# Attention on one core: VectorE joins the two halves of a unit's output directly after the low part of the probabilities

## The chip, the cores and the metric

The kernel runs on one core of a Trainium2 chip. The metric is the device time of one execution in microseconds (us), the lower the better. The five engines of the core (TensorE or PE, VectorE or DVE, ScalarE or ACT, GpSimd or POOL, and SyncE or SP, which here issues the DMAs) run their own queues in order and meet only at semaphores.

## The reference

One encoder layer is applied to two sequences, of 512 and of 1024 tokens. The part that the change touches is the attention of the token mixing:

```python
q = rmsnorm(q.reshape(B, S, N_Q_HEADS, HEAD_DIM), q_norm)      # 8 heads of 64; 2 key heads
...
def block(qblk):
    s = jnp.einsum('bkgqd,bksd->bkgqs', qblk, k).astype(jnp.float32)
    p = jax.nn.softmax(s, axis=-1).astype(v.dtype)
    return jnp.einsum('bkgqs,bksd->bkgqd', p, v)
```

Before it stands the projection `h @ w_in` of the normalised input, of which the queries, keys and values are a small part; most of its columns (for the mLSTM branch and the gates) are computed later, in gaps. After it come a bidirectional mLSTM, gates, an output projection and a gated MLP with a convolution.

## The kernel before, in words

Every product is made in three passes (`mm3`, L79 to L81): high part by high, low by high, high by low. A float32 operand is split by ACT, which copies the rounded high part, and by DVE, which subtracts it and so keeps the low part.

**Units and slots.** Attention works through 24 units, numbered 0 to 23 here: a unit is one head by one chunk of 512 queries. Units 0 to 3 and 12 to 15 have 512 keys and take 2 steps of 256 keys; the others have 1024 keys and take 4. The 80 steps are laid out by hand in slots: each engine's queue is one loop over the slots, with 4 slots of lead. In slot i

- PE does some groups' worth of the fill (below), turns a later unit's maxima (`turn_top`, L1035), weighs the values with the probabilities of step i (`weigh`, L1060 and L1061, into the PSUM bank pO), makes the scores of step i+2 (`scores`, L1046 and L1047), sums and inverses of an ended unit (`sums`, L1071; `turn_inverse`, L1078), and "pieces" (L1028), the scores from which a later unit's row maxima are taken, with fill between and after them. A piece waits until the piece two before it has been reduced.
- ACT takes the exponentials (L825) and their high part (L831), stores and splits for the fill (L573, L560), and in a unit's last slot copies the upper half of pO, which holds the product with the low part of the values, to `o_half` (`halve`, L842).
- POOL adds the probabilities of each step to a running sum: L812 (a copy) for a unit's first step, L815 for the others, as soon as the exponentials of a step are there.
- DVE keeps the low part of the probabilities (`keep_lo`, L909), and in a unit's last slot folds the row sums (`fold`: an addition L914, a cast L918, a subtraction L920), takes the fill's low part (`fill.low`, L566, tile win_lo, called the split below), reduces the pieces to maxima (L894 and L896), makes a unit's maxima ready (`top`, L905), and joins the halves: `add_halves` (L926) adds the lower half of pO to `o_half`, and so writes `o_sum`.

`weigh` of the next unit's first step overwrites pO, so it waits for `o_added`. `sums` waits for the fold and for `normalise` of the unit before (L942), `turn_top` for `top`.

**The fill.** The rest of the input projection runs in between: groups of 8 contraction steps for 128 output columns by 512 tokens (L79 to L81 into pZ_a), some 4 of them a slot. The split of group g+2 is made in the slot after the one in which group g ended, and PE's first matmul of group g+2 waits for it. On SP, the load of group g+4's weights waits for the same split, and behind it in the queue stand the store of group g and, at three places, the loads of the next normalised input tiles (`load_h`, L535).

Of the kernel before, what the change touches and what calls it, by code (L numbers as in the profile page):

```python
# [598 lines left out]
def attention(nc, k):  # L599

    with ExitStack() as ctx:
# [13 lines left out]

        UNITS = [(g, c, NQ // NKV * g + j) for g in range(NKV) for c in range(NCH) for j in range(NQ // NKV)]
        KT = [SEG_OF_CHUNK[c][1] - SEG_OF_CHUNK[c][0] for _, c, _ in UNITS]
        STEPS = [(u, s) for u in range(len(UNITS)) for s in range(KT[u] // 2)]
        NU, NS = len(UNITS), len(STEPS)
# [60 lines left out]
        def slots():  # L680
            return range(-LEAD, NS)

        def ending(i):

            return [u for u in range(NU) if FIRST[u + 1] == i + 1]

        def starting(i):
            return [u for u in range(NU) if FIRST[u] == i]

        def ended_before(i):  # L690

            return ENDS[i + LEAD - 1] if i > -LEAD else []
# [192 lines left out]
        def _(dve):  # L885
            def reduce(u, p):
                n = KT[u] // 4
                qb, s = p // n, p % n
                at = BEGUN[u] + p
                dve.wait_ge(pieced, at + 1)  # L890
                if n == 1:
                    if u and p == 0:
                        dve.wait_ge(m_turned, u)
                    dve.tensor_reduce(tops[:, qb, H2:H2 + 1], pM[:, piece_bank(at), :], AX_X, ALU.max).then_inc(reduced, 1)  # L894
                else:
                    dve.tensor_reduce(top2[:, qb, s:s + 1], pM[:, piece_bank(at), :], AX_X, ALU.max).then_inc(reduced, 1)  # L896

            def top(u):
                dve.wait_ge(reduced, BEGUN[u + 1])
                if KT[u] == 4:  # L900
                    dve.sem_inc(topped, 1)
                else:
                    if u:
                        dve.wait_ge(m_turned, u)
                    dve.tensor_tensor(tops[:, :, H2:H2 + 1], top2[:, :, 0:1], top2[:, :, 1:2], ALU.max).then_inc(topped, 1)  # L905

            def keep_lo(i):
                dve.wait_ge(hi_done, i + 1)
                dve.tensor_tensor(p_lo[:, i % 3, :], probs[:, i % 2, :], p_hi[:, i % 3, :].bitcast(F32),  # L909
                                  ALU.subtract).then_inc(lo_done, 1)  # L910

            def fold(u):
                dve.wait_ge(added_up, FIRST[u + 1])
                dve.tensor_tensor(s_f[:, :], acc[:, u % 2, 0:CH], acc[:, u % 2, CH:2 * CH], ALU.add).then_inc(folded, 1)  # L914
                dve.wait_ge(folded, u + 1)
                if u:
                    dve.wait_ge(summed, u)
                dve.tensor_copy(s_hi[:, :], s_f[:, :]).then_inc(fold_hi, 1)  # L918
                dve.wait_ge(fold_hi, u + 1)
                dve.tensor_tensor(s_lo[:, :], s_f[:, :], s_hi[:, :].bitcast(F32), ALU.subtract).then_inc(fold_split, 1)  # L920

            def add_halves(u):
                dve.wait_ge(halved, u + 1)
                if u >= 2:
                    dve.wait_ge(normed, u - 1)
                dve.tensor_tensor(o_sum[:, u % 2, :], pO[0:H2, :], o_half[:, :], ALU.add).then_inc(o_added, 1)  # L926

            def invert(u):
                dve.wait_ge(summed, u + 1)
                dve.reciprocal(rinv[:, :], pD[:, 0:8].rearrange("p (q e) -> p q e", e=2)[:, :, 0]).then_inc(inverted, 1)  # L930
                dve.wait_ge(inverted, u + 1)
                if u:
                    dve.wait_ge(r_turned, u)
                dve.tensor_tensor(rwide[:, :, :], wide_ones, rinv[:, :].unsqueeze(2).to_broadcast([P, 4, P]),
                                  ALU.mult).then_inc(widened, 1)

            def normalise(u):
                dve.wait_ge(r_turned, u + 1)
                dve.wait_ge(o_added, u + 1)
                if u >= 2:  # L940
                    dve.wait_ge(a_out[u % 2], 16 * (u // 2))
                dve.tensor_tensor(o_out[:, u % 2, :], o_sum[:, u % 2, :], pD[0:H2, :], ALU.mult).then_inc(normed, 1)  # L942
# [11 lines left out]
            def gate_scans(n):  # L954
                if n == 0:
                    dve.wait_ge(g_act, 5)
                    dve.scalar_tensor_tensor(out=gf[:, :], in0=gf[:, :], scalar=0.0, in1=t0[:, :],
                                             op0=ALU.min, op1=ALU.subtract).then_inc(g_dve, 1)
                elif n < 5:
                    dve.wait_ge(g_dve, 1)  # L960
                    scan(t1, gf, ALU.add, n - 1)
                elif n == 5:
                    dve.wait_ge(g_dve, 5)
                    dve.tensor_tensor(gi[:, :], gi[:, :], t1[:, :], ALU.subtract).then_inc(g_dve, 1)
                elif n < 10:
                    dve.wait_ge(g_dve, 6)
                    scan(t0, gi, ALU.max, n - 6)
                elif n == 10:
                    dve.wait_ge(g_dve, 10)
                    dve.tensor_scalar(gf[:, :], t0[:, :], -1.0, None, ALU.mult).then_inc(g_dve, 1)  # L970
                elif n == 11:
                    dve.wait_ge(g_dve, 11)
                    dve.tensor_tensor(t0[:, :], gf[:, :], t1[:, :], ALU.subtract).then_inc(g_dve, 1)
# [6 lines left out]
            for i in slots():  # L980
                if i + 1 >= 0 and i + 1 < NS:
                    keep_lo(i + 1)
                for u in ending(i - 2):
                    invert(u)
                for u in ending(i - 3):
                    normalise(u)
                for u in ending(i):
                    fold(u)
                for g in ended_before(i):
                    fill.low(dve, g + 2)  # L990
                for u, p in PIECES[i + LEAD]:
                    reduce(u, p)
                for u in starting(i + 4):
                    top(u)
                for u in ending(i):
                    add_halves(u)
                if i >= SCANS_FROM and (i - SCANS_FROM) % 2 == 0:
                    gate_scans((i - SCANS_FROM) // 2)
            for g in ended_before(NS):
# [1452 lines left out]
```

## Time and profile before

| | |
|---|---|
| time, median of 3 runs | 2631.99 us (2628.03 to 2634.36) |
| the profiled execution's own time | 2627.01 us |
| its span | 2625.2 us |
| PE busy in the span | 2474.0 us (94%) |
| DVE busy | 1696.9 us (65%) |
| ACT busy | 882.7 us (34%) |
| POOL busy | 562.8 us (21%) |
| mean granted TensorE clock | 0.974 of full speed |

The busy times are those of the whole program, with stages of different limits. Attention lies between about 215 and 735 us of the span. The profiled execution is 5 us faster than the median of the runs that were timed.

### The profile page before, as it was taken

The page shows a single profiled execution, that of the slowest core. Times are in us where ns is not written, and L with a number is a line of the kernel's source. Part 1 is how long each engine was busy: PE and PEld are TensorE (multiplying, and loading weights), DVE is VectorE, ACT ScalarE, POOL GpSimd, SP SyncE. Part 2 cuts the span into 40 slices and gives each one's busy share as a digit, 9 for nine tenths or more (in the row PEclk, how much of TensorE's full clock was granted, in tenths as well). Part 3 has the DMA queues.
Part 4 walks back from the last instruction along what each step waited for, and adds up shares of the span by engine and source line. Part 5 has one row for each costly group of instructions (what it writes and reads, how often), then busy time and mean ns, then how long its engine had stood idle before and what let it go on. Part 6 is the DMA issues. An engine that isn't in the chain of part 4 may idle for free.

```text
span 2625.2 us, 32868 instructions
## 1 busy us (share of the span) xinstructions
PE 2474.0 (94%) x11264; PEld 2023.0 (77%) x11264; DVE 1696.9 (65%) x2310; ACT 882.7 (34%) x1485; POOL 562.8 (21%) x477
## 2 busy tenths in 40 slices
PE   7889999999989999996999999999999999999995
PEld 6767777777768787785878878888888888888884
DVE  5536888867647776764545566576576576576577
ACT  4324655555445564553112322112112112112113
POOL 2431333233236564552210000000000000000004
PEclk9999999999989999998999999999999999999997
DMA  6755343443463645335554210110111101101105
GB/s 215 200 150 145 109 146 88 122 142 97 132 183 107 212 116 158 101 85 196 193 180 133 96 56 26 32 36 28 32 32 32 32 29 35 32 25 39 32 24 192
DMA packets 288779, 263.90 MB, mean 101 GB/s; under 512 B 20632, under 2 KB 227736, under 8 KB 288672
## 3 DMA queue, kind: packets, MB, share of 16 engines
q1 hardware_dynamic: 283344, 249.44, 31.8%
q10 hardware_dynamic: 5328, 13.11, 1.3%
q8 instruction: 58, 0.95, 0.2%
q14 instruction: 49, 0.40, 0.1%
HBM read 193.25 MB, written 69.26 MB: 100 GB/s over the span
## 4 chain that ended last, share of the span: by engine, by line
PE 50%; issue 1%; POOL 1%; DMA 1%; DVE 1%; ACT 1%; POOLq 0%; SPq 0%; ACTq 0%; DVEq 0%
PE pVal L81 7%; PE pVal L79 7%; PE pVal L80 7%; PE pG L79 5%; PE pG L81 5%; PE pG L80 5%; PE pD L79 2%; PE pD L81 2%; PE pD L80 2%; PE pY L79 2%; PE pY L80 2%; PE pY L81 2%; PE pB L79 1%; PE pB L80 1%; PE pB L81 1%
## 5 line engine op out<-in xcount | busy, mean ns | idle before, releaser
L2159 DVE TENSOR_TENSOR y_sum<-y_sum,pVal 128x512 f32<-128x512 f32 x240 | 163.3, 687 | 216.0 <-PE pVal L81 216.0
L1908 POOL TENSOR_TENSOR y_sum<-y_sum,branch_hi 128x1024 f32<-128x1024 f32 x12 | 28.3, 2361 | 1240.6 <-DVE y_sum L2194 1240.6
L79 PE MATMUL pG<-branch_hi,wg_hi 128*128 128x512 f32 x528 | 208.9, 396 | 2.4 <-issue 2.4
L81 PE MATMUL pG<-branch_lo,wg_hi 128*128 128x512 f32 x528 | 208.8, 396 | 0.0
L80 PE MATMUL pG<-branch_hi,wg_lo 128*128 128x512 f32 x528 | 208.8, 395 | 0.0
L81 PE MATMUL pVal<-branch_lo,wv_hi 128*128 128x512 f32 x528 | 205.6, 389 | 0.0
L79 PE MATMUL pVal<-branch_hi,wv_hi 128*128 128x512 f32 x528 | 205.4, 389 | 0.0
L80 PE MATMUL pVal<-branch_hi,wv_lo 128*128 128x512 f32 x528 | 205.4, 389 | 0.0
L566 DVE TENSOR_TENSOR win_lo<-win_raw,win_hi 128x1024 fp32r<-128x1024 f32 x96 | 131.1, 1365 | 95.7 <-ACT win_hi L560 95.5
L1978 ACT ACT_TABLE_LOAD x22 | 28.2, 1283 | 478.4 <-DVE conv L2141 478.4
L815 POOL TENSOR_TENSOR p_sum<-p_sum,probs 128x1024 f32<-128x1024 f32 x56 | 136.2, 2433 | 244.4 <-ACT probs L825 244.4
L1321 POOL TENSOR_TENSOR w_sum<-w_sum,w_all 128x512 f32<-128x512 f32 (+3 forms) x128 | 151.7, 1185 | 169.4 <-DVE w_all L1448 160.2
L79 PE MATMUL pZ_a<-hT_hi,win_hi 128*128 128x512 f32 x368 | 150.0, 408 | 21.1 <-DMA hT_lo<-hT_lo_scratch 9.9
L2159 DVE TENSOR_TENSOR y_sum<-y_sum,pD 128x512 f32<-128x512 f32 x240 | 164.1, 687 | 0.0
L79 PE MATMUL pZ_m<-hT_hi,win_hi 128*128 128x512 f32 x368 | 153.2, 416 | 7.2 <-PEq L2344 6.1
L80 PE MATMUL pZ_a<-hT_hi,win_lo 128*128 128x512 f32 x368 | 146.8, 399 | 0.0
L80 PE MATMUL pZ_m<-hT_hi,win_lo 128*128 128x512 f32 x368 | 146.7, 399 | 0.0
L81 PE MATMUL pZ_m<-hT_lo,win_hi 128*128 128x512 f32 x368 | 146.7, 399 | 0.0
L81 PE MATMUL pZ_a<-hT_lo,win_hi 128*128 128x512 f32 x368 | 146.3, 398 | 0.0
L825 ACT ACTIVATE probs<-pS 128x512 f32<-128x512 f32 x160 | 87.0, 595 | 143.9 <-PE pS L1047 143.0
L909 DVE TENSOR_TENSOR p_lo<-probs,p_hi 128x1024 fp32r<-128x1024 f32 x80 | 124.6, 1558 | 8.5 <-ACT p_hi L831 7.3
L896 DVE TENSOR_REDUCE att_top<-pM 128x1 f32<-128x512 f32 x128 | 86.5, 688 | 65.7 <-PE pM L1028 64.5
(288 smaller groups left out, 6350.1 us busy)
## 6 DMA issues: line engine op xcount, KB each, us to landing
win_raw<-in_w_in SPq DMA_DIRECT2D x96, 512.0 KB, 4.0
zT_scratch<-z_st SPq DMA_DIRECT2D x96, 256.0 KB, 4.2
ffn_raw<-in_w_up SPq DMA_DIRECT2D x44, 512.0 KB, 3.7
sig<-zT_scratch SPq DMA_DIRECT2D x16, 768.0 KB, 6.3
ffn_raw<-in_w_down SPq DMA_DIRECT2D x22, 512.0 KB, 4.3
hT_hi<-hT_hi_scratch SPq DMA_DIRECT2D x40, 256.0 KB, 4.7
hT_lo<-hT_lo_scratch SPq DMA_DIRECT2D x40, 256.0 KB, 5.1
m_raw<-zT_scratch SPq DMA_DIRECT2D x36, 256.0 KB, 3.4
```

Source lines behind the costliest of these rows:

```text
L79: pe.matmul(out, w_hi, x_hi, start=first, stop=False, **kw)
L80: pe.matmul(out, w_lo, x_hi, start=False, stop=False, **kw)
L81: return pe.matmul(out, w_hi, x_lo, start=False, stop=last, **kw)
L566: dve.tensor_tensor(self.w_lo[:, g % 2], self.raw[:, g % 2], self.w_hi[:, g % 2].bitcast(F32), ALU.subtract).then_inc(self.split, 1)
L815: pool.tensor_tensor(acc[:, u % 2, :], acc[:, u % 2, :], probs[:, i % 2, :], ALU.add).then_inc(added_up, 1)
L825: act.activation(probs[:, i % 2, a * CH:(a + 1) * CH], pS[:, a, :], ACT.Exp).then_inc(exped, 1)
L896: dve.tensor_reduce(top2[:, qb, s:s + 1], pM[:, piece_bank(at), :], AX_X, ALU.max).then_inc(reduced, 1)
L909: dve.tensor_tensor(p_lo[:, i % 3, :], probs[:, i % 2, :], p_hi[:, i % 3, :].bitcast(F32), ALU.subtract).then_inc(lo_done, 1)
L1321: pool.tensor_tensor(w_sum[:, j % 2, d, cols], w_sum[:, j % 2, d, cols], w_all[:, x % RING, cols], ALU.add).then_inc(added_up, 1)
L1908: pool.tensor_tensor(r, r, x_row(t), ALU.add).then_inc(f_added, 1)
L1978: act.activation(gelu[:, :], conv[:, :], ACT.Gelu_apprx_tanh, bias=b).then_inc(s.gelu_done, 1)
L2159: dve.tensor_tensor(y_sum[:, t, cut(h)], y_sum[:, t, cut(h)], down_bank(2 * t + h), ALU.add).then_inc(s.summed, 1)
```

## The change

Inside a unit's last slot DVE gets the same instructions in another order. Before: low part of the probabilities, fold, split, maxima, join of the halves. After: low part of the probabilities, join of the halves, split, fold, maxima. No instruction is added or removed, and no other engine's queue changes.

```diff
@@ -985,15 +985,15 @@
                 for u in ending(i - 3):
                     normalise(u)
                 for u in ending(i):
-                    fold(u)
+                    add_halves(u)
                 for g in ended_before(i):
                     fill.low(dve, g + 2)
+                for u in ending(i):
+                    fold(u)
                 for u, p in PIECES[i + LEAD]:
                     reduce(u, p)
                 for u in starting(i + 4):
                     top(u)
-                for u in ending(i):
-                    add_halves(u)
                 if i >= SCANS_FROM and (i - SCANS_FROM) % 2 == 0:
                     gate_scans((i - SCANS_FROM) // 2)
```

## Rows read from the trace of the kernel before

**Rows 1.** Busy time of each engine in attention (windows view; clock, DMA share, GB/s last).

```profile
215.00:735.00 520.00, 492.41 (x2258) 391.99 (x2257) 396.78 (x482) 277.69 (x389) 161.19 (x80) 0.98 0.42 121
```

**Rows 2.** Waits in attention: us in total, times, longest us.

```profile
PEld pO L1060 <- issue: 15.8, 20, 3.8
PE pO L1060 <- DVE o_sum L926: 7.0, 11, 3.4
```

**Rows 3.** Timeline around the end of unit 9: start us, us, engine, line, operation [idle before].

```profile
426.23 0.60 ACT L842 ACTIVATE o_half<-pO 64x512 f32<-64x512 f32 x1 [1.66 <-PE pO L1061]
...
426.54 0.68 DVE L914 TENSOR_TENSOR p_fold<-p_sum 128x512 f32<-128x512 f32 x1
427.25 0.43 DVE L918 CAST p_fold_hi<-p_fold 128x512 fp32r<-128x512 f32 x1
427.71 0.69 DVE L920 TENSOR_TENSOR p_fold_lo<-p_fold,p_fold_hi 128x512 fp32r<-128x512 f32 x1
...
429.62 0.67 DVE L926 TENSOR_TENSOR o_sum<-pO,o_half 64x512 f32<-64x512 f32 x1
...
428.64 2.40 POOL L815 TENSOR_TENSOR p_sum<-p_sum,probs 128x1024 f32<-128x1024 f32 x1 [4.06 <-ACT probs L825]
...
430.44 0.47 PE L1060 MATMUL pO<-p_hi,v_both 128*128 128x512 f32 x1
```

**Rows 4.** Timeline around the end of unit 4.

```profile
301.23 3.38 DVE L566 TENSOR_TENSOR win_lo<-win_raw,win_hi 128x1024 fp32r<-128x1024 f32 x1
...
300.75 2.78 POOL L815 TENSOR_TENSOR p_sum<-p_sum,probs 128x1024 f32<-128x1024 f32 x1 [4.06 <-ACT probs L825]
...
304.66 0.50 PE L79 MATMUL pZ_a<-hT_hi,win_hi 128*128 128x512 f32 x1 [2.90 <-DVE win_lo L566]
```

**Rows 5.** Timeline around the end of unit 8.

```profile
400.27 2.76 DVE L920 TENSOR_TENSOR p_fold_lo<-p_fold,p_fold_hi 128x512 fp32r<-128x512 f32 x1
...
399.89 2.59 POOL L815 TENSOR_TENSOR p_sum<-p_sum,probs 128x1024 f32<-128x1024 f32 x1 [4.06 <-ACT probs L825]
...
404.97 0.47 PE L1060 MATMUL pO<-p_hi,v_both 128*128 128x512 f32 x1 [3.39 <-DVE o_sum L926]
```

**Rows 6.** Windows behind the end of unit 8, columns as in the first group.

```profile
404.90:409.20 4.30, 4.23 (x13) 3.37 (x13) 2.19 (x2) 0.25 (x1) 0.00 (x0) 0.60 0.23 46
```

**Rows 7.** Timeline of the mLSTM stage: VectorE and GpSimd starting almost together, twice.

```profile
762.78 0.68 DVE L1433 SCALAR_TENSOR_TENSOR mk_lo<-m_raw,mk_hi 128x512 fp32r<-128x512 f32 x1
...
762.79 1.26 POOL L1321 TENSOR_TENSOR w_sum<-w_sum,w_all 128x256 f32<-128x256 f32 x1
...
903.96 1.80 DVE L1503 TENSOR_TENSOR h_part<-h_chunk,n_rs 128x512 f32<-128x512 f32 x1
...
903.92 1.29 POOL L1321 TENSOR_TENSOR w_sum<-w_sum,w_all 128x512 f32<-128x512 f32 x1 [3.47 <-DVE w_all L1448]
```

**Rows 8.** Timeline around the end of unit 1.

```profile
245.02 0.59 ACT L842 ACTIVATE o_half<-pO 64x512 f32<-64x512 f32 x1
...
246.81 2.38 POOL L815 TENSOR_TENSOR p_sum<-p_sum,probs 128x1024 f32<-128x1024 f32 x1 [6.04 <-ACT probs L825]
...
247.48 1.10 PE L1028 MATMUL pM<-k_stack,q_stack 128*128 128x512 f32 x2 [0.52 <-DVE att_top L896]
```

**Rows 9.** Timeline around the end of unit 23, the last.

```profile
708.83 0.59 ACT L842 ACTIVATE o_half<-pO 64x512 f32<-64x512 f32 x1 [4.45 <-PE pO L1061]
...
709.46 0.68 DVE L926 TENSOR_TENSOR o_sum<-pO,o_half 64x512 f32<-64x512 f32 x1 [0.66 <-ACT o_half L842]
...
708.83 0.38 SPq L522 DMA_DIRECT2D win_raw<-in_w_in  x1
...
714.77 0.50 PE L79 MATMUL pZ_a<-hT_hi,win_hi 128*128 128x512 f32 x1 [3.22 <-DMA hT_lo<-hT_lo_scratch]
```

**Rows 10.** Timeline of the slot after unit 9: the maxima made ready, and their turn.

```profile
436.05 0.42 DVE L905 TENSOR_TENSOR att_tops<-att_top 128x4 f32<-128x4 f32 x1
...
436.53 0.66 PE L1035 MATMUL pM<-ident,att_tops 128*128 128x128 f32 x4
```

## The prediction

> **What bounds the kernel now.** I read the windows of attention first. There the reader is to see that PE is busy 492 of 520 us, DVE 397, ACT 278 and POOL 161 [rows 1]: PE sets the end, and another engine counts only where PE waits for it. The view of waits says where: before the first `weigh` of a unit, PE's weight loads were idle 15.8 us in 20 places and its matmuls 7.0 us, mostly for o_sum [rows 2]. Then I went through the 24 unit ends in the timeline, engine by engine. Unit 9 is a plain one [rows 3]: the join writes o_sum from 429.62 to 430.29, and `weigh` starts 0.15 behind it, at 430.44; matmuls that don't wait start 0.23 apart, and by that PE lost 0.26 here. o_half had been there since 426.83. DVE did the fold and the maxima first. Over the 20 ends these losses are 0.23 to 0.76 us each, and 3.55 at unit 8: 11.1 us together, between the 7.0 and the 15.8 of the waits view.
>
> **The clock of one end.** Let H be the end of o_half. DVE takes up work released by ACT 0.03 later (709.46 against 709.42 at unit 23 [rows 9]). From starts to next starts the join takes 0.60, the fold's addition 0.71, its cast 0.46, its subtraction 0.61 [rows 3], the split 1.14. POOL's addition for the next step but two starts at H+1.81 (428.64 less 426.83), and that distance is 1.81 to 1.82 at units 9 to 21: both hang on PE. POOL's queue, PE's and ACT's are unchanged.
>
> What matters is that POOL's addition and a DVE instruction with two SBUF inputs exclude each other. At unit 8 POOL asks at 399.89, while DVE's cast (399.81 to 400.24) runs; it takes 2.59 in place of 2.40, and the subtraction behind the cast takes 2.76 in place of 0.69 [rows 3, 5]. At unit 4 POOL gets in behind the subtraction and the split takes 3.38, ending 1.08 behind POOL; PE waits 2.90 [rows 4]. So POOL's 2.4 us slip in between two DVE instructions; only the maxima and the join, which read PSUM, run beside it. Before, at most ends POOL's addition fell beside the maxima and the join, and cost `keep_lo` some tenths. Now the fold starts 0.6 later without a split in the slot and 1.7 later with one, both beside the wait for H, and meets it. The Trainium skill has the same (SBUF — State Buffer, "Who interferes with whom"): a VectorE instruction with two SBUF inputs and a GpSimd one that reads SBUF take turns for a whole instruction, whichever issues first going first. It speaks against this change; by it alone, ties apart, the sum below stands, and a reader who leaves it out has rows 4 and 5.
>
> **What the move gives.** The 11.1 us. At units 4 and 22 the split comes before the fold: it ends at 301.3 in place of 304.6, and PE's 3.06 there and 0.22 at unit 22 go: 3.3. Behind unit 8's wait the granted clock fell to 0.60 for 4.3 us [rows 6], and the stretch from `weigh` to `sums` took 4.2 in place of unit 9's 2.6: 1.5 more. In all 15.9.
>
> **What it costs.** (a) Unit 1 has four maxima in its last slot, and PE's third piece waits for the first of them. H is 245.61. Join 245.64, split 246.25 to 247.47; POOL asks at 246.81 and holds to about 249.7; addition to 250.25, cast, subtraction to 251.3, first maximum 252.0. The piece came at 247.48 [rows 8]: 4.5. Without POOL in between it would be 249.9: 2.4.
> (b) Unit 23: the fold and the split did not wait for ACT, and H is 709.42, so the split starts at 710.06 and ends at 711.25 in place of 708.80. SP's load of weights left at 708.83 right behind it, and the loads of hT in the queue behind, for which PE waited until 714.77 [rows 9]. All slide 2.45.
> (c) `sums` needs the fold, and at units with a short one before also `normalise`, behind the next `keep_lo`. With the times as above it waits 1.1 at unit 0, 2.7 at 2, 1.0 at 3, 2.2 at 15, 0.4 at 22: 7.4.
> (d) At the long ends 16 to 21 the split runs from H+0.63, the fold's addition starts at H+1.77, 0.04 ahead of POOL; POOL holds from H+2.3 to 4.7, fold to 5.7, maxima to 6.8, the next `keep_lo` to 8.0. POOL's following addition, asked at H+6.95, runs 7.85 to 10.25, and L905 ends behind it. L905 ended at 436.47 and the turn came at 436.53 [rows 10]: PE's own pace brings it there at H+9.4, so it waits 0.9, six times: 5.3. Likewise 0.8 at unit 4, 1.5 at 5, 2.0 at 8. In all 9.6.
> (e) Units 6 and 10 lose nothing: POOL there comes late enough, or one maximum is left. At 7, 9 and 11 to 14 there is no split, and the fold's subtraction starts at H+0.03+0.60+0.71+0.46 = H+1.80 against POOL's H+1.81: a tie. If DVE is first, they cost 1.1 (mostly unit 13's four maxima, 0.7). If POOL is first, 2.4, 2.3, 1.1, 1.4, 2.9 and 0.8: 10.9. In the mLSTM stage DVE at 762.78 went ahead of POOL at 762.79 and kept its 0.68, POOL at 903.92 ahead of DVE at 903.96, which took 1.80 [rows 7]. So the earlier start wins, be it by 0.01, and I lean to DVE: 4 of the 1.1 to 10.9.
>
> Sum: -15.9 + 4.5 + 2.45 + 7.4 + 9.6 + 4 = +12.1; with the bounds of (e) +9.1 to +19. All this is made against the profiled execution's own 2627.0 us (span 2625.2), 5.0 below the median. I add it to the median: 2644 us. DVE's total work is unchanged, and the end stages (mLSTM, projection, MLP) are only shifted. Against a fresh run of before at 2627 it would be 2639.
>
> **The rivals.** *The gain stands.* If POOL doesn't slip in (its addition waits out DVE's row of instructions, or the fold is let through), (a) falls to 2.4, (c) to about 0.7, (d) and (e) to 0.5 and unit 23's 2.45 stays: -15.9 + 6 = -10, 2622 us. For it: DVE has idle time in attention (397 of 520), and the maxima wait for PE in most slots. Against it: units 4 and 8. The sign turns where less than 9.5 of the 21.5 us of (a), (c) and (d) is paid.
> *Half of it is absorbed.* The second-round waits of (c) and (d) are worked out two steps ahead; if DVE catches up in the slot after, some 12 of these 17 go: 2632, within 0.2% (which is about what a measurement of this kernel can tell from no change).
> *POOL wins every tie.* Then (e) is 10.9, and at ends 16 to 21 the addition of the fold waits too; `keep_lo` then ends up behind POOL's next addition, and each turn waits 2.4 in place of 0.9: +19 + 9 = +28, 2660 us. PE stalls of this length may bring the half clock as at unit 8, 1.5 each.
>
> **Numbers.** Forecast, +6 to +20: 0.52, its own range 2638 to 2652. POOL wins: 0.14. Absorbed: 0.16. Gain stands: 0.18. Slower by over 0.2% (5.3 us) holds the first two and a little of the third, 0.68; the same 0.14; faster 0.18. The range leaves out the best of the gain and what lies past the ties: 2625 to 2661.
>
> **What would show it.** The wait of `weigh` for o_sum is gone at all 20 ends. The fold's instructions (L914, L918, L920) come out with times of 2 to 3 us, above their 0.69, at units 0 to 4 and 15 to 22, where before only one did. PE's new waits are for L905, for `normalise` (L942) and once for a maximum at unit 1. The wait for hT at unit 23 grows by 2.4. At units 9 to 14 the length of L920 tells who won the tie. The prediction is wrong if L905 is there in time although the fold was held up, or if the fold isn't held up at all.

## The result, and the profile after

The median went from 2631.99 us (7 runs, 2627.87 to 2639.42) to 2650.84 us (7 runs, 2647.63 to 2652.81): a ratio of 1.0070 with a 95% interval from 1.0054 to 1.0085, 18.9 us slower. The forecast was 2644, with 2625 to 2661 around it. The profiled execution took 2651.7 us, its span is 2649.9, and its granted clock is 0.966 over the span, against 0.974 before.

The chain ahead of the first `weigh` is the same in both kernels. From there to the turn of the gates (the matmul of L1084), the windows of the two kernels cover the same work. Columns: the stretch, its length, busy time and instruction counts of PE, PEld, DVE, ACT and POOL, then granted clock, DMA share and GB/s. Before:

```profile
225.06:731.82 506.76, 480.94 (x2192) 382.75 (x2190) 388.54 (x470) 268.45 (x374) 159.38 (x79) 0.98 0.41 119
```

After:

```profile
221.65:750.23 528.58, 489.52 (x2191) 392.75 (x2190) 418.31 (x470) 268.45 (x374) 176.58 (x79) 0.95 0.40 114
```

The stretch is 21.8 us longer. ACT's busy time is the same to the hundredth. DVE, with the same 470 instructions, is busy 29.8 us longer, and POOL, with the same 79, is busy 17.2 longer: they hold each other up, though no semaphore stands between the instructions in question. On PE the 21.8 split into 13.2 of idle time (25.8 to 39.1) and 8.6 of matmuls that took longer, with the clock granted at 0.95 instead of 0.98. The starts agree with this: in before 35 matmuls of 512 columns were followed by the next one 0.38 to 0.48 us later, in after 75, where 0.23 is usual; these 40 make 7.7 of the 8.6. The rest of the span's 24.7 is -3.4 ahead of the first `weigh` and +6.3 behind the gates, neither of which the change touches; the kernels below show 2 to 10 there as well, so the one profiled execution of before was short behind the gates, and the medians are the better measure of the whole.

PE's waits in the attention of after (us in total, times, longest us), against [rows 2]:

```profile
PE pM L1035 <- DVE att_tops L905: 10.9, 9, 2.5
PE pZ_a L79 <- DMA hT_lo<-hT_lo_scratch: 10.6, 4, 4.2
PE pDen L1071 <- DVE o_out L942: 8.2, 3, 3.7
...
PE pM L1028 <- DVE att_top L896: 5.7, 2, 5.1
PE pDen L1071 <- DVE p_fold_lo L920: 1.6, 2, 1.1
...
PE pZ_a L79 <- DVE win_lo L566: 1.1, 1, 1.1
```

The wait of L1060 for o_sum, 7.0 us of PE's matmul queue before, is gone. In its place stand the maxima's turn (1.0 before), `sums` waiting for `normalise` (1.1 before) or for the fold, and one maximum. Unit 1's end, where [rows 8] had the third piece at 247.48, shows how one comes about (start us, us, engine, line, operation):

```profile
243.13 0.68 DVE L926 TENSOR_TENSOR o_sum<-pO,o_half 64x512 f32<-64x512 f32 x1 [1.42 <-ACT o_half L842]
243.74 1.21 DVE L566 TENSOR_TENSOR win_lo<-win_raw,win_hi 128x1024 fp32r<-128x1024 f32 x1
244.87 2.85 DVE L914 TENSOR_TENSOR p_fold<-p_sum 128x512 f32<-128x512 f32 x1
...
248.22 0.69 DVE L920 TENSOR_TENSOR p_fold_lo<-p_fold,p_fold_hi 128x512 fp32r<-128x512 f32 x1
248.83 1.28 DVE L896 TENSOR_REDUCE att_top<-pM 128x1 f32<-128x512 f32 x2
...
244.29 2.88 POOL L815 TENSOR_TENSOR p_sum<-p_sum,probs 128x1024 f32<-128x1024 f32 x1 [7.41 <-ACT probs L825]
...
249.57 1.39 PE L1028 MATMUL pM<-k_stack,q_stack 128*128 128x512 f32 x2 [5.12 <-DVE att_top L896]
250.76 0.63 PE L79 MATMUL pZ_a<-hT_hi,win_hi 128*128 128x512 f32 x1
251.19 0.63 PE L80 MATMUL pZ_a<-hT_hi,win_lo 128*128 128x512 f32 x1
```

The join starts 0.03 behind o_half; DVE's split is running when POOL asks at 244.29, the fold's addition behind the split takes 2.85 instead of 0.68, and the first maximum starts at 248.83, 5.7 behind the join. PE stands still for 5.12. The last two lines show what comes behind that: matmuls 0.43 apart. One window from the last 2 us of this wait on, and one around unit 3's wait, show the granted clock of such stretches (columns as above):

```profile
247.50:254.30 6.80, 4.73 (x13) 3.60 (x14) 5.55 (x9) 0.00 (x0) 0.00 (x0) 0.58 0.41 131
```

```profile
285.60:297.70 12.10, 9.83 (x36) 7.82 (x34) 8.35 (x11) 6.13 (x6) 3.76 (x2) 0.72 0.48 119
```

Unit 2's end, where `sums` waits for `normalise`:

```profile
267.31 2.81 DVE L920 TENSOR_TENSOR p_fold_lo<-p_fold,p_fold_hi 128x512 fp32r<-128x512 f32 x1
270.04 1.27 DVE L896 TENSOR_REDUCE att_top<-pM 128x1 f32<-128x512 f32 x2
271.24 1.47 DVE L909 TENSOR_TENSOR p_lo<-probs,p_hi 128x1024 fp32r<-128x1024 f32 x1
272.63 0.67 DVE L942 TENSOR_TENSOR o_out<-o_sum,pDen 64x512 f32<-64x512 f32 x1
...
273.45 0.24 PE L1071 MATMUL pDen<-att_ones,p_fold_hi 128*128 128x2 f32 x1 [3.66 <-DVE o_out L942]
```

Unit 9, the plain end of [rows 3], in the slot of the join and the one behind it:

```profile
437.43 0.68 DVE L926 TENSOR_TENSOR o_sum<-pO,o_half 64x512 f32<-64x512 f32 x1 [0.24 <-ACT o_half L842]
438.04 0.67 DVE L914 TENSOR_TENSOR p_fold<-p_sum 128x512 f32<-128x512 f32 x1
438.75 0.43 DVE L918 CAST p_fold_hi<-p_fold 128x512 fp32r<-128x512 f32 x1
439.21 0.69 DVE L920 TENSOR_TENSOR p_fold_lo<-p_fold,p_fold_hi 128x512 fp32r<-128x512 f32 x1
...
439.21 2.94 POOL L815 TENSOR_TENSOR p_sum<-p_sum,probs 128x1024 f32<-128x1024 f32 x1 [4.06 <-ACT probs L825]
```

Both engines start at 439.21, and DVE keeps its 0.69. The same pair starts 0.00 to 0.01 apart at units 7 and 9 to 14, and DVE is first at each. At unit 16, a long end, POOL asks 0.04 behind the fold's addition and gets in behind it:

```profile
566.32 0.68 DVE L914 TENSOR_TENSOR p_fold<-p_sum 128x512 f32<-128x512 f32 x1
567.02 2.52 DVE L918 CAST p_fold_hi<-p_fold 128x512 fp32r<-128x512 f32 x1
...
573.84 1.03 DVE L905 TENSOR_TENSOR att_tops<-att_top 128x4 f32<-128x4 f32 x1
...
566.36 2.90 POOL L815 TENSOR_TENSOR p_sum<-p_sum,probs 128x1024 f32<-128x1024 f32 x1 [4.36 <-ACT probs L825]
571.44 3.40 POOL L815 TENSOR_TENSOR p_sum<-p_sum,probs 128x1024 f32<-128x1024 f32 x1 [2.18 <-ACT probs L825]
...
574.92 0.66 PE L1035 MATMUL pM<-ident,att_tops 128*128 128x128 f32 x4 [0.87 <-DVE att_tops L905]
```

L905, a maximum over 128x4 elements that took 0.42 in [rows 10], is held until POOL's following addition ends at 574.84, and takes 1.03.

Unit 23, where PE waits for hT as in [rows 9]:

```profile
733.09 0.80 PE L79 MATMUL pZ_a<-hT_hi,win_hi 128*128 128x512 f32 x1 [4.24 <-DMA hT_lo<-hT_lo_scratch]
```

The sum by unit: the time from the `weigh` of one end's slot to the `weigh` of the next end's slot, after less before, in us, beside what the prediction's steps make of it.

| unit ends | predicted | measured |
|---|---|---|
| 0, 1, 2, 3 | 0.7, 4.5, 2.1, 0.7 | 0.90, 6.03, 3.24, 4.41 |
| 4, 5, 6 | -2.7, 0.8, -0.3 | -2.75, 2.06, 2.19 |
| 8 | -3.1 | -1.64 |
| 7 and 9 to 14 | DVE first: about -0.5; POOL first: about +9 | -1.16 |
| 15 | 1.5 | 2.41 |
| 16 to 21 | 2.8 | 3.13 |
| 22, 23 | 0.2, 2.45 | 0.46, 2.55 |

### The profile page after: what moved, and what is told of

It reads as the page before. It is cut to its first block, busy times and chain, and to the rows that moved or that the text cites. A ratio compares the mean times of both kernels' runs of the same rounds, so it can differ in the third digit from the quotient of the medians.

```text
span 2649.9 us, 32868 instructions
## 1 busy us (share of the span) xinstructions
PE 2485.1 (94%) x11264; PEld 2035.0 (77%) x11264; DVE 1726.9 (65%) x2310; ACT 882.9 (33%) x1485; POOL 580.2 (22%) x477
## 4 chain that ended last, share of the span: by engine, by line
PE 50%; issue 1%; POOL 1%; DMA 1%; DVE 0%; ACT 0%; POOLq 0%; SPq 0%; ACTq 0%; DVEq 0%
PE pVal L81 7%; PE pVal L79 7%; PE pVal L80 7%; PE pG L79 5%; PE pG L81 5%; PE pG L80 5%; PE pD L79 2%; PE pD L80 2%; PE pD L81 2%; PE pY L79 2%; PE pY L80 2%; PE pY L81 2%; PE pB L79 2%; PE pB L81 2%; PE pB L80 2%
## 5 line engine op out<-in xcount | busy, mean ns | idle before, releaser
L815 POOL TENSOR_TENSOR p_sum<-p_sum,probs 128x1024 f32<-128x1024 f32 x56 | 153.2, 2736 | 247.0 <-ACT probs L825 247.0
L79 PEld LDWEIGHTS pG<-branch_hi,wg_hi 128*128 128x128 f32 x528 | 99.5, 188 | 26.5 <-issue 2.6
```

The source lines that it names most:

```text
L79: pe.matmul(out, w_hi, x_hi, start=first, stop=False, **kw)
L815: pool.tensor_tensor(acc[:, u % 2, :], acc[:, u % 2, :], probs[:, i % 2, :], ALU.add).then_inc(added_up, 1)
```

## The experiments

Each kernel was timed against the kernel before on the same chip, and the ratios are against it. The edits shown are against the changed kernel, where nothing else is said. "Attention" is the stretch from the first `weigh` to the gates in the profiled executions, against the 506.76 us of before. That measure has a limit: at ends that a kernel leaves as before most stretches agree with before's to a few hundredths, but those of units 2, 4, 6, 8, 15 and 23, where PE has waits of 1.5 us and more in the kernel before too, differed by 0.9 to 3.0 us in one or another of the kernels. "Half clock" is the time in this stretch for which the trace has the clock granted at half, 1.2 instead of 2.4 GHz: 20.5 us before, 51.2 after. Matmuls of 512 columns that don't wait start 0.43 apart in it and not 0.23; PE was idle in 0.7 us of it before and in 5.9 after.

### Taking GpSimd's addition away

Two kernels, before and after the change, in which the addition of each unit's second step covers 2 of 1024 columns, so that nearly nothing stands on the port at a unit's end. The row sums leave out that step (and hold 1.0 more in each place, since the copy is made an addition). That addition of a constant takes 2.77 us in place of the copy's 1.04, once a unit, so GpSimd's work is moved as well as cut:

```diff
-    pool.tensor_copy(acc[:, u % 2, :], probs[:, i % 2, :])...
+    pool.tensor_scalar(acc[:, u % 2, :], probs[:, i % 2, :], 1.0, None, ALU.add)...
...
+    n = 2 if s == 1 else 2 * CH
-    pool.tensor_tensor(acc[:, u % 2, :], acc[:, u % 2, :], probs[:, i % 2, :], ALU.add)...
+    pool.tensor_tensor(acc[:, u % 2, 0:n], acc[:, u % 2, 0:n], probs[:, i % 2, 0:n], ALU.add)...
```

> The kernel before, with GpSimd's addition for the second step of every unit cut to 2 of 1024 columns (so the row sums leave out that step, and a one is added to each sum in the first step to keep them above zero). This addition is the one that meets VectorE in a unit's last slot. Theory (the collision with this addition is what costs): the waits at units 4 and 8, which came from it, go: 3.06 - 0.9 and 3.55 + 1.5 of half clock, some 7 us, 2625. Rival (a late VectorE costs in itself, GpSimd does not matter): within 2 us of before, 2632.

> The changed kernel with the same addition cut to 2 columns. Theory: the change turns into a gain, since fold and split are no longer interrupted: the 11 us of waits for o_sum go, unit 1 pays 2.4 and unit 23 2.5: about 2620 to 2625, 25 to 30 under the changed kernel and up to 5 under e1. The fold's three instructions keep their 0.68, 0.43 and 0.69 everywhere. Rival (late VectorE in itself): about 12 above e1, PE still waits at the turns of the maxima.

Measured: 2625.14 us with the old order, ratio 0.9962 (0.9948 to 0.9976), attention -9.8, half clock 10.2. With the new order 2621.83 us, ratio 0.9957 (0.9942 to 0.9972), attention -8.0, half clock 27.3. Without that addition the change costs nothing that can be measured (the two intervals overlap); with it, it costs 0.0070. So this edit is worth 0.0038 of the time to the old order and 0.0113 (1.0070 less 0.9957) to the new one, some 30 us. At the long ends 16 to 21 the new order gains 0.32 to 0.57 each here, where it lost 0.42 to 0.69 in the full kernel. What stays without any collision is 1.5 at unit 23, 1.7 at unit 6 (within that unit's scatter) and above all unit 1 (+4.9), whose four maxima still come behind the join, the split and the fold:

```profile
PE pM L1029 <- DVE att_top L897: 3.5, 2, 3.0
```

The wait of 3.0 is the prediction's 2.4 "without POOL in between"; the other 1.9 of the 4.9 lie at half clock behind it.

### Other places for the fold, the split and the join

The fold behind the maxima, the join still first:

```diff
     for g in ended_before(i):
         fill.low(dve, g + 2)
-    for u in ending(i):
-        fold(u)
     for u, p in PIECES[i + LEAD]:
         reduce(u, p)
     for u in starting(i + 4):
         top(u)
+    for u in ending(i):
+        fold(u)
```

> Join, split, maxima, top, fold: the fold goes behind the maxima, which read PSUM and run beside GpSimd. Theory: GpSimd's addition then runs beside the maxima at the ends with a split; unit 1's third piece waits 0.6 in place of 4.5 (and no half clock there); 2622 to 2632, faster than the changed kernel by 20 and near or under before. At ends without a split (5 to 14) the fold now meets the addition, so some turns of the maxima may wait, up to 2 us each. Rival (late fold holds up the sums): sums wait at every end and the time is 2640 or more.

Measured: 2648.3 us, ratio 1.0049 (1.0035 to 1.0064), attention +15.4. That is a miss: it was to be 2622 to 2632. The long ends did gain, 0.23 to 0.47 each, and unit 1 lost only 0.6. But ends 7 and 9 to 12, which have no split in their slot, lost 0.8 to 3.3 each where the changed kernel gained 0.07 to 0.44. The rest of the 15.4 lies mostly at units 2 (3.5), 23 (2.8), 6 (2.2) and 5 (1.8). The timeline of VectorE, GpSimd and TensorE behind unit 9 in this kernel:

```profile
434.95 1.99 DVE L914 TENSOR_TENSOR p_fold<-p_sum 128x512 f32<-128x512 f32 x1
...
439.18 3.42 DVE L566 TENSOR_TENSOR win_lo<-win_raw,win_hi 128x1024 fp32r<-128x1024 f32 x1
...
433.97 2.42 POOL L815 TENSOR_TENSOR p_sum<-p_sum,probs 128x1024 f32<-128x1024 f32 x1 [4.06 <-ACT probs L825]
439.05 2.47 POOL L815 TENSOR_TENSOR p_sum<-p_sum,probs 128x1024 f32<-128x1024 f32 x1 [2.66 <-ACT probs L825]
...
444.06 0.66 PE L1035 MATMUL pM<-ident,att_tops 128*128 128x128 f32 x4 [2.18 <-DVE att_tops L905]
```

A fold that waits for the maxima now meets the addition that it used to get ahead of by 0.01. Its delay is passed to the next slot, where the split meets POOL's following addition (3.42), and the turn of the maxima is 2.18 late. The best place of the fold depends on whether a split stands in the slot. The expectation had named these waits, up to 2 us each, but its time left them out.

The split first, then the fold and the maxima, the join last. This is the order of before with only the split moved:

```diff
-    for u in ending(i):
-        add_halves(u)
     for g in ended_before(i):
         fill.low(dve, g + 2)
     for u in ending(i):
         fold(u)
...
     for u in starting(i + 4):
         top(u)
+    for u in ending(i):
+        add_halves(u)
```

> Split, fold, maxima, join: the old order with only the split moved ahead of the fold; the join stays last. Theory: the split was in time at all ends but unit 4's, where PE then waits for o_sum instead, and the fold meets GpSimd only at unit 15 (2 us): 2630 to 2635. Rival (the split ahead of the fold brings the gain and the move of the join the loss): 2625 or less.

Measured: 2654.16 us, ratio 1.0083 (1.0062 to 1.0105), attention +21.7. A miss again, by 19 us or more. The losses are at unit 0 (5.4), 1 (4.9), 4 (4.1), 15 (2.7) and 22 (3.9). Unit 4's end in this kernel:

```profile
308.57 1.21 DVE L566 TENSOR_TENSOR win_lo<-win_raw,win_hi 128x1024 fp32r<-128x1024 f32 x1
309.70 0.68 DVE L914 TENSOR_TENSOR p_fold<-p_sum 128x512 f32<-128x512 f32 x1
310.41 2.51 DVE L918 CAST p_fold_hi<-p_fold 128x512 fp32r<-128x512 f32 x1
...
314.76 0.67 DVE L926 TENSOR_TENSOR o_sum<-pO,o_half 64x512 f32<-64x512 f32 x1
...
309.86 2.77 POOL L815 TENSOR_TENSOR p_sum<-p_sum,probs 128x1024 f32<-128x1024 f32 x1 [4.06 <-ACT probs L825]
...
315.58 0.77 PE L1060 MATMUL pO<-p_hi,v_both 128*128 128x512 f32 x1 [3.34 <-DVE o_sum L926]
```

The fold meets POOL as in the changed kernel, and the join stands behind everything, so the whole delay falls on `weigh` at once. In its attention PE waits 21.1 us in 12 places for o_sum, against 7.0 in 11 before. So work put ahead of the fold, and not the join in particular, makes it meet POOL.

The join, the fold, and the split behind them:

```diff
-    for g in ended_before(i):
-        fill.low(dve, g + 2)
     for u in ending(i):
         fold(u)
+    for g in ended_before(i):
+        fill.low(dve, g + 2)
```

> Join, fold, split, maxima: of the changed kernel only the fold and the split are exchanged. Theory (each split that comes behind the fold waits for GpSimd too): the split now ends at o_half + 5.8 and PE waits for it at the next group, 2.6 more at unit 0, 3.2 at 21, 3.5 at 22, 1.5 at 19 and 20, and unit 23's loads go 1.9 later: some 12 us over the changed kernel and half clock beside it, 2663 to 2667. Rival (the order of fold and split does not matter, since VectorE's total is the same): 2651.

Measured: 2676.18 us, ratio 1.0163 (1.0141 to 1.0185), attention +43.6, half clock 61.4. The direction was foreseen, and the loss came out 9 to 13 us larger than expected. In this kernel the split is what POOL holds up, and PE's fill waits for it:

```profile
PE pZ_a L79 <- DVE win_lo L566: 20.9, 10, 3.6
PE pM L1035 <- DVE att_tops L905: 12.3, 6, 2.5
```

### Parts of the change by units

The new order from unit 4 on, the old one at units 0 to 3:

```diff
     for u in ending(i):
-        add_halves(u)
+        add_halves(u) if u >= 4 else fold(u)
...
     for u in ending(i):
-        fold(u)
+        if u >= 4:
+            fold(u)
...
+    for u in ending(i):
+        if u < 4:
+            add_halves(u)
```

> The changed order from unit 4 on, the old order at units 0 to 3. By the profile after, the shift of PE grows by 14.5 us over those four ends (8 by the prediction's ledger, the rest half clock behind longer stalls): 2636. If only the ledger's own 8 us belong to them, 2643.

Measured: 2635.4 us, ratio 1.0003 (0.9989 to 1.0017), attention +5.6, half clock 27.3: as expected. Units 0 to 3 alone are worth 0.0067 of the change's 0.0070, some 17.6 us; the prediction had 8.0 for them (0.7, 4.5, 2.1 and 0.7), the stretches of the profile have 14.6. Each ratio's interval reaches some 0.0015 either way, so the 17.6 is good to about 5 us. The profiled execution of this kernel, 6 us above its median, has +6.7 from unit 4 on, of which the medians show hardly anything.

The new order at unit 1 alone (against the kernel before):

```diff
     for u in ending(i):
-        fold(u)
+        add_halves(u) if u == 1 else fold(u)
     for g in ended_before(i):
         fill.low(dve, g + 2)
+    for u in ending(i):
+        if u == 1:
+            fold(u)
...
     for u in ending(i):
-        add_halves(u)
+        if u != 1:
+            add_halves(u)
```

> The old order everywhere but at unit 1, which has the changed one. Theory: PE waits 4.5 us at the third piece, and half clock behind it costs 1.5 more: 6.0 over before, 2638. Rival (what unit 1 loses is made up behind it): within 2 us of before, 2632.

Measured: 2638.56 us, ratio 1.0030 (1.0017 to 1.0042), +6.2 by the medians, and +6.44 in unit 1's stretch: as expected. One end makes a third of the whole loss, 5.1 of it waiting and the rest at half clock.

The same at unit 23 alone (the edit above with 23 for 1):

> The old order everywhere but at unit 23. Theory: fold and split wait there for o_half, SP's load of the weights and the loads of hT behind it leave 2.45 later, and PE waits that much longer: 2634.5. Rival (the loads of hT are late for another reason, and the slide is hidden): 2632.

Measured: 2636.46 us, ratio 1.0003 (0.9988 to 1.0017). The interval holds both nothing and the 2.5 us, so the time does not settle it. The profile has +1.63 in unit 23's stretch. The slide is there as worked out: the matmul that waits for hT starts 7.87 us behind the end of o_half, against 5.35 in [rows 9]. Its wait for hT is 4.3 in place of 3.22, and a wait of 1.1 for the split itself is new.

### GpSimd waits until VectorE is through the fold

One wait more on GpSimd's queue, in the changed kernel and in the kernel before; no VectorE instruction is moved:

```diff
     pool.wait_ge(added_up, i)
+    if s == 1 and u:
+        pool.wait_ge(fold_split, u)
     pool.tensor_tensor(acc[:, u % 2, :], acc[:, u % 2, :], probs[:, i % 2, :], ALU.add)...
```

> The changed kernel with nothing left out; GpSimd's addition for the second step of a unit waits until the fold of the unit before is done, so it can't come between the fold's instructions. Theory (the loss is GpSimd slipping in between): the fold's instructions keep 0.68, 0.43 and 0.69, the turns of the maxima at the long ends wait 0 to 0.3 in place of 1.0, unit 1 loses some 3 to 5 in place of 6, unit 23 its 2.5: 2620 to 2628, faster than before. Rival (a late fold costs in itself, whoever holds it up): 2645 or more, as the added wait makes GpSimd late too.

> The kernel before with the same wait on GpSimd: the control for e9. Theory: only units 4 and 8, where GpSimd got between, gain, 2.2 and 5: 2625. Then e9 less e10 is what the change of order brings by itself, -5 to +3. Rival: no change, 2632.

Measured: 2635.74 us in the changed kernel, ratio 1.0005 (0.9991 to 1.0018), attention +2.5, half clock 27.3; 2626.94 us in the kernel before, ratio 0.9973 (0.9961 to 0.9985), attention -5.7, half clock 17.1. The wait takes 0.0065 of the changed kernel's 0.0070 away with no work left out, and ends 16 to 21 turn from +0.42 to +0.69 each into -0.09 to -0.34. It is also worth 0.0027 to the old order, at units 4 and 8, where [rows 4, 5] showed POOL slipping in. For the old order that is as expected. For the new one it is a miss: 2620 to 2628 was expected, level with the old order or ahead of it, and it is 0.0032 (8.4 us) behind: unit 1 still costs 3.7, unit 2 1.0, units 15 and 23 about 2 each. The fold's three instructions keep 0.68, 0.43 and 0.69 at all 24 ends here, so the waits are no longer those of a collision at the fold (a split is still held up once, to 3.43, behind unit 8):

```profile
PE pDen L1073 <- DVE o_out L944: 6.0, 4, 2.6
PE pM L1030 <- DVE att_top L898: 3.5, 2, 3.0
```

### An order for each kind of end

The runs above give for each unit the order that served it best: the join first and the fold last at units 4, 8 and 16 to 21 (a split in the slot), the join and then the fold at 7 and 9 to 12 (no split), the old order elsewhere (against the kernel before):

```diff
+EARLY = (4, 7, 8, 9, 10, 11, 12, *range(16, 22))
...
     for u in ending(i):
-        fold(u)
+        if u in EARLY:
+            add_halves(u)
+        if u not in (4, 8, *range(16, 22)):
+            fold(u)
...
     for u in ending(i):
-        add_halves(u)
+        if u not in EARLY:
+            add_halves(u)
+        if u in (4, 8, *range(16, 22)):
+            fold(u)
```

> Each unit's last slot in the order that its own stretch measured best in the runs so far: join first and fold last at units 4, 8 and 16 to 21; join first, then fold, at 7 and 9 to 12 (no split there); the old order at 0 to 3, 5, 6, 13 to 15, 22 and 23. Theory (the ends are separate, and each pays by where the addition of GpSimd meets VectorE): the stretches add up to -3.7 - 0.4 - 2.6 - 1.1 - 2.2 = -10 us, 2623, faster than before by 0.4%. Rival (the gain of a moved join is given back in the next stretch): within 3 us of before.

Measured: 2618.68 us, ratio 0.9952 (0.9934 to 0.9969), attention -11.7, half clock 13.7. It beats both kernels, the one before by 13.7 us. The ends that it touches sum to -9.9 in the profile, the -10 that was expected; the other 1.8 of the -11.7 come from ends that it leaves as before, and are scatter. PE's waits for VectorE in its attention:

```profile
PE pM L1042 <- DVE att_tops L905: 2.6, 2, 1.5
PE pDen L1085 <- DVE att_rwide L934: 2.5, 3, 1.2
PE pO L1067 <- DVE o_sum L926: 2.5, 5, 0.6
PE pDen L1078 <- DVE o_out L942: 1.1, 1, 1.1
```

## Why the prediction was right, and where its sum was short

**The gain.** The waits for o_sum are gone, and ends at which VectorE was not held up gained what the rows of before promised: 0.31 to 0.44 at units 7 and 9 to 11. Unit 4, where the fold was held up, gained 2.75 against a net of 2.7.

**The collision** is the mechanism, and it is shown three ways. One of the fold's three instructions takes 2.5 to 2.9 at each of units 0 to 5, 8 and 15 to 22, 15 ends where the prediction's list of signs had 13 (it left out 5 and 8); taking the addition away leaves the new order level with the old; making it wait takes away 0.0065 of 0.0070.

**Step (a)**, unit 1: 4.5 forecast, a wait of 5.1, and 6.0 to 6.4 in the stretch and, by the unit alone, in the time. **Step (c)**, `sums`: 7.4 forecast; the rows for L942 and L920 hold 9.8 together, of which 1.1 were there before, so 8.7 are new. **Step (d)**, the turns of the maxima: 9.6 forecast, 10.9 measured, 1.0 of it there before; at the long ends L905 was held up as worked out, and the six ends together came out at 3.1 against a net of 2.8. **Step (b)**, unit 23: 2.45 forecast, 2.55 in the stretch, though the run for this unit alone has 1.63 there and its time can't tell it from nothing. The matmul that waits for hT starts 2.46 later behind o_half, as worked out, but the wait for hT did not grow by the 2.4 that was named as a sign: it grew by 1.0, from 3.22 to 4.24, and 1.1 of the slide was spent waiting for the split.

**Step (e)**, the ties: DVE was first at all seven ends, which is the low bound of 1.1 and not the 4 that went into the sum. By the prediction's own sum it should then have come out at +9.1.

**What fell short** is that the sum gave each new stall only its own length. The half clock was booked once, as a gain of 1.5 at unit 8, and was named for new stalls only in a rival. The two window rows of the result put a number to it: 8.6 of the 21.8 us are longer matmuls, where the ledger (the prediction's steps added up) had 1.5 less than nothing, so 10.1 of the 12.7 by which the measured 21.8 passes 9.1 are the clock; the other 2.6 are longer waits. Time at half clock grew from 20.5 to 51.2 us. It shows most where long stalls were new: at units 1, 2 and 3 it lasted 6.8 us each, and they have 13.7 us in place of 7.3, and the kernel that leaves them in the old order has the half clock down to 27.3. The tie term was priced 2.9 too high and the clock and waits 12.7 too low, so the two errors partly cancel: the medians have +18.9 against the forecast's +12.1. The mechanism was foreseen; that 2650.84 still lies inside the forecast's own range of 2638 to 2652, 1 us below its end, is in part luck.

**The rivals.** "The gain stands" asked that POOL doesn't slip in; the experiment that takes most of the addition away has the new order at 2621.83, the rival's 2622, but that agreement is luck: the old order gains in it as well, and with the whole addition waiting its turn the new order is at 2635.74. The full kernel is far from either. "Half of it is absorbed" fell: the second-round waits came at their size. "POOL wins every tie" fell at every end.

**What stays open.** At units 6 and 15 the stretch of after is 2.19 and 2.41 longer, of which the ledger has -0.3 and 1.5. PE waits there for hT or `sums`, and kernels that leave these ends untouched differ from before by 1.45 and 2.98 at unit 6 and -0.58 and -2.25 at unit 15, so one profile can't say how much of it is the change. Why the clock falls behind some stalls of 3 us and not behind others was not settled: in the kernel before, 3.3 us between two matmul starts at unit 4 were followed by no half clock, and 1.5 us at unit 2 by 3.4 us of it; in the run of unit 1 alone the same untouched 3.3 us at unit 4 had 3.4 us of it behind them; and in the run of unit 23 alone, where units 6 and 8 are untouched, it lasted 6.8 and 10.2 us there, against none and 3.4 in before. This makes much of the scatter of these stretches, and it means that one profile fixes the 8.6 us of longer matmuls only roughly. The 8.4 us between the two kernels in which GpSimd waits are accounted for by ends (units 1, 2, 15, 23), but no run takes their waits apart.

## What to carry to other kernels

Moving an operation to the front of an engine's queue moves everything behind it back, and the price is decided where those instructions then meet another engine on a shared resource: list the start of each of them against the other engine's, at every kind of place in the loop, since here GpSimd asking 0.01 us behind the fold's last instruction cost next to nothing at seven ends, and asking 0.04 behind its first held up the rest of the fold at seven more, and the best order differed between ends with a split and without one. New stalls of the matrix engine of some 3 us are to be booked with a chance of the slow clock behind them; here that made 8.6 of 21.8 us. And when two engines collide, a wait on the one with slack is a change of one line to try first: here it gained 0.0027 for the old order, where moving the join at every end lost 0.0070 and moving it by kind of end gained 0.0048.

## What the runs showed of the hardware

- VectorE kept its 0.69 in all seven near ties with GpSimd, in which its record starts 0.00 to 0.01 ahead; GpSimd's addition then took 2.94 instead of 2.40. The Trainium skill (SBUF — State Buffer, "Who interferes with whom") has the two take turns on a shared port, with the first to issue going first; these rows agree as far as their hundredths reach.
- Being held up does not depend on the size of the held operation: a maximum over 128x4 elements took 1.03, in place of 0.42, behind a 128x1024 addition, and a cast with a single SBUF input took 2.52 at unit 16 instead of 0.43, though the prediction's rule was worded for two inputs.
- Matmuls of 128x512 started 0.43 apart in stretches behind some of the stalls and 0.23 elsewhere, the two levels of 1.2 and 2.4 GHz; a window of 12.1 us around unit 3's wait had a mean granted clock of 0.72. The same stall of 3.3 us at unit 4 had no half clock behind it in one execution and 3.4 us of it in another.
